# The first layer's mixer output product as three products of high and low parts, by quarters of 256 columns

## The chip, the cores and the metric

The kernel runs on one core of a Trainium2 chip. The core has a matrix engine (TensorE), a vector engine (VectorE), a scalar engine (ScalarE), GpSimd and the DMA queues of SyncE (SP) and ScalarE; each takes its own instructions in order and they wait for each other by semaphores. The metric is the device time of one execution in microseconds. Matmuls write to PSUM, eight banks of 512 float32 columns; VectorE and ScalarE take the results out.

## The reference

A two-layer decoder for 256 tokens of width 1024, all float32. Layer 0 begins with a mixer of two kinds of heads, whose results are joined and mapped by one output projection; then come a normalisation, cross attention into 256 memory tokens, and a mixture of 16 experts. The part that the change touches:

```
o_a = (o * jax.nn.silu(z)).reshape(b, s, DN_WIDTH)                 # 4 heads of 128
o_b = dilated_attention(qd, kd, vd).transpose(0, 2, 1, 3).reshape(b, s, DA_WIDTH)   # 8 heads of 64
y = jnp.concatenate([o_a, o_b], -1) @ w_out                        # (256, 1024) @ (1024, 1024)
h = layer_norm(DEEPNORM_ALPHA * h + y, ln_g[0, 0], ln_b[0, 0])
y = memory_cross_attention(h, mem, w_q, w_kv, w_o)                 # k, v = mem @ w_kv
```

## The kernel before

The program is one list of steps (`trunk_steps`, in segments `a`, `b`, `c` with the two expert phases between them). Every engine walks the whole list in order and does its share of the steps that name it in `TAKES`; a step is known to the others by a counter of its engine. The order of the list is thus the order of every engine's queue. Weights come through a ring of six slots, each of 1024 rows by 512 columns (2 MB), loaded by SP in the order of `stream`; a slot is loaded again when TensorE has done the last step that reads it.

Two forms of product stand side by side. A plain one (`by_token`, `by_feature`) multiplies float32 by float32 with 512 columns at a time. A split one (`by_token_split`, `by_feature_split`, `by_token_gated`) writes each operand as a high part (float32r) and a low part, the rest, and adds up three products of 256 columns: high x low, high x high, low x high. Its weights are split beforehand by a step `w_split`: ScalarE copies the 256 columns into one of two buffers `w_high` (L1165), and VectorE then subtracts this from the slot in place (L1652, `ring_low`). `w_split` waits until the split step before last has been multiplied, as its `w_high` is free then. `with_weight_splits` puts a `w_split` into the list:

```
early = s[0] in ("qkv", "qd") or (len(before) > 1 and not is_split(before[-2]))
ahead = before[-2] if len(before) > 1 and early else before[-1]
out.insert(out.index(ahead), ("w_split", s))
```

Here `before` holds the weight products so far. A split therefore stands directly in front of the last such product, or in front of the one before it where that one is not split itself.

The steps around the change, in the old list: `z 0`, `d_pv 2`, `d_scores 7`, `vnew 1`, `d_pT 6`, `o 1`, `d_probs 7`, `onorm 0`, `osq 1`, `z 1`, `oT 0`, `d_pT 7`, the early part of `y` for token half 0, `onorm 1`, `d_pv 3`, the early part for token half 1, `oT 1`, `y` (half 0, tokens 0), two splits of `mem`, `y` (half 0, tokens 1), split of `xk 0`, `y` (half 1, tokens 0), split of `xk 1`, `y` (half 1, tokens 1), then statistics, reciprocal root (GpSimd) and normalisation of both token halves, then `xk 0`, split of `xk 2`, `xk 1` and so on. `d_pv` is the attention's product with the values, copied by ScalarE (L1102) to `catT`; `oT` transposes the other heads' output on TensorE, copied by VectorE (L1596) to `catT`. `y` multiplies `catT` with a half of the output weights (L2273, L2286, L1804), plain float32 with 512 columns; VectorE adds it to `h` (L1603) and takes statistics (L1604). L1609 to L1617 are the normalisation. `xk` are the keys of the memory tokens, split, copied by ScalarE (L1173). ScalarE's queue issues the loads of the normalisation's gains (L908, `gains`) after `d_pv 3`.

The second layer's mixer has its output product in the split form already: `yq`, four quarters of 256 columns (TensorE L1873 to L1875, VectorE L1778 and L1782), with list `yq 0`, two splits of `mem`, split of quarter 2, `yq 1`, split of quarter 3, `yq 2`, split of the next product, `yq 3`, a further split put there by hand, and the normalisation.

Of the kernel before, what the change touches and what calls it, by code (L numbers as in the profile page):

```python
# [34 lines left out]
F32 = mybir.dt.float32  # L35
# [3 lines left out]
ALU = mybir.AluOpType  # L39
# [3 lines left out]
P = 128  # L43
# [38 lines left out]
def trunk_steps():  # L82
# [25 lines left out]
    def projected(l, s):  # L108
        return [("y", l, s, half, t) for half in range(2) for t in range(2)]

# [28 lines left out]
    for k in range(1, 7):  # L139
# [6 lines left out]
        if k < 6:  # L146
# [26 lines left out]
    a = with_weight_splits(a)  # L173
    a.insert(a.index(("w_split", ("qkv", 0, 1))) + 1, ("params",))
# [13 lines left out]
    "vd": (PE, DVE), "d_scores": (PE, DVE), "d_probs": (ACT, DVE), "d_pT": (PE, ACT), "d_pv": (PE, ACT),  # L188
    "vnew": (PE, ACT), "state": (PE, ACT), "kstate": (PE, DVE), "qstate": (PE, ACT), "o": (PE, DVE),
    "osq": (ACT,), "onorm": (DVE,), "oT": (PE, DVE), "y_first": (PE,), "y": (PE, DVE), "ln_stats": (DVE,), "ln_rstd": (POOL,), "ln_norm": (DVE,),  # L190
# [20 lines left out]
def trunk_kernel(nc, x, mem, ab_w_in, ab_conv_w, ab_a_log, ab_dt_bias, ab_norm_w, ab_w_out, sc_w_in, sc_conv_w,  # L211
# [31 lines left out]
    for n, seg in enumerate(segments):  # L243
        filled = [s for s in seg if PE in takes(s) and s[0] != "y_first"]
# [5 lines left out]
        for s in seg:  # L250
            if s[0] == "y_first":

                y = ("y", *s[1:])
# [32 lines left out]
    def out_slots(w, l, s):  # L286
        for half in range(2):
            if (l, s) == (1, 0):
# [37 lines left out]
    with ExitStack() as ctx:  # L326
# [107 lines left out]
        catT = hn.rearrange("p a b -> p (a b)").rearrange("p (a b) -> p a b", a=KD)  # L434
# [459 lines left out]
        def _(act):  # L894
# [83 lines left out]
            for n, seg in enumerate(segments):  # L978
                if n:
                    experts(n - 1)  # L980
                for step in seg:
# [118 lines left out]
                    elif kind == "d_pv":  # L1100
                        _, hp = step
                        ins = nc.scalar.activation(catT[:, NH + hp, :], psum(step)[:, 0:T], ACTF.Copy)  # L1102
                        done(ins)
                        if hp == 3:

                            act.wait_ge(*at(PE, ("d_scores", NA - 1)))
                            gains(0, 0)
# [25 lines left out]
                    elif kind == "x_split":  # L1133
# [5 lines left out]
                        if source != "x":  # L1139
                            act.wait_ge(*{("mem", 0): at(PE, ("y", 0, 0, 0, 0)), ("xq", 0): at(PE, ("xv", 0, 1, 1)),  # L1140
# [8 lines left out]
                    elif kind == "w_split":  # L1149
# [7 lines left out]
                        if step[1] in (("xk", 0, 0), ("xk", 0, 1)):  # L1157

                            act.wait_ge(*at(PE, ("y", 0, 0, 0, 0)))
# [1221 lines left out]
```

## Time and profile before

| | |
|---|---|
| median of 3 runs | 996.72 us (996.4 to 1000.03) |
| the profiled execution | 1000.09 us, of which its span is 998.5 us |
| TensorE matmul | 948.5 us busy, 95% of the span, 5526 instructions |
| TensorE weight load | 636.8 us, 64% |
| VectorE | 453.8 us, 45%, 779 instructions |
| ScalarE | 277.5 us, 28%, 431 instructions |
| mean granted TensorE clock | 0.986 of full speed |

The page divides the span into 40 slices; the product in question lies in the slices from 168 to 198 us, where TensorE shows 9 tenths and more and the granted clock full speed. In the rows, "idle before" is how long the engine had nothing to do before an instruction, with the one that released it behind the arrow. A float32 matmul is recorded as two matmuls. PE is TensorE, DVE VectorE, ACT ScalarE, ACTq ScalarE's issuing of DMAs.

### The profile page before, as it was taken

To read this page: it belongs to the slowest core of one execution; us is meant where nothing else is said; L and a number is where in the kernel's file an instruction comes from. 1 tells how busy PE (TensorE), PEld (TensorE's weight loads), DVE (VectorE), ACT (ScalarE), POOL (GpSimd) and SP (SyncE) were. 2 spreads that over 40 slices of the span, in tenths; PEclk is the share of its full clock that TensorE was granted. 3 is DMA by queue.
4 is the path that set the end of the run, shared out by engine and by line. 5 is a ranking of instruction groups with operands and counts; after the bars stand their busy time and mean duration, and the time that the engine had idled before them with its cause. 6 is when DMAs were issued, how large, how long until landed. Compare 5 with 4: busy or idle time off the path is not lost.

```text
span 998.5 us, 13727 instructions
## 1 busy us (share of the span) xinstructions
PE 948.5 (95%) x5526; PEld 636.8 (64%) x5526; DVE 453.8 (45%) x779; ACT 277.5 (28%) x431; POOL 33.7 (3%) x51
## 2 busy tenths in 40 slices
PE   7999899999999999999998999999998999999984
PEld 6999885599956634343443899999855443434331
DVE  4765863545344433232221776774345332323216
ACT  4454547234311211111110443434312111111100
POOL 2010420000000000000000000000000000000000
PEclk9989999999999999999999999999998999999998
DMA  9955102454447499999999974409358799999992
GB/s 341 345 189 185 49 2 83 140 203 144 152 171 331 170 408 426 416 424 424 420 424 413 389 294 169 169 6 337 123 241 348 283 423 419 422 426 418 423 428 80
DMA packets 72106, 281.02 MB, mean 281 GB/s; under 512 B 6605, under 2 KB 7029, under 8 KB 51573
## 3 DMA queue, kind: packets, MB, share of 16 engines
q1 hardware_dynamic: 69808, 273.88, 69.4%
q10 hardware_dynamic: 2244, 6.38, 1.7%
q8 instruction: 39, 0.64, 0.3%
q14 instruction: 15, 0.11, 0.0%
HBM read 279.20 MB, written 1.05 MB: 281 GB/s over the span
## 4 chain that ended last, share of the span: by engine, by line
PE 80%; DVE 6%; DMA 5%; SPq 3%; ACT 3%; issue 2%; DVEq 0%; POOL 0%; ACTq 0%
PE ps L1804 38%; PE ps L1919 19%; PE ps L1928 9%; DMA ring<-in_moe_w_down 4%; PE ps L1810 3%; PE ps L1815 2%; PE ps L2286 2%; PE ps L2273 2%; DMA ring<-in_ab_w_in 1%; DVE ring_low L1652 1%; SPq L681 1%; SPq L648 1%; SPq L658 1%; PE ps L1873 1%; PE ps L1874 1%
## 5 line engine op out<-in xcount | busy, mean ns | idle before, releaser
L1804 PE MATMUL ps<-split 128*128 128x256 f32 x1312 | 240.0, 286 | 1.2 <-DVE ring_low L1652 1.2
L1804 PEld LDWEIGHTS ps<-split 128*128 128x128 f32 x1312 | 205.1, 192 | 2.8 <-issue 1.3
L1919 PE MATMUL ps<-ring,hT 128*64 128x512 f32 x640 | 167.7, 593 | 0.0
L1804 PE MATMUL ps<-split,ring_low 128*128 128x256 f32 x496 | 141.4, 285 | 0.0
L1652 DVE TENSOR_TENSOR ring_low<-ring,split 128x2048 fp32r<-128x2048 f32 x45 | 103.2, 2297 | 55.6 <-ACT split L1165 55.5
L1928 PE MATMUL ps<-ring,arena 128*64 128x512 f32 x512 | 113.8, 595 | 6.0 <-DMA ring<-in_moe_w_down 4.3
L1919 PE MATMUL ps<-arena,hT 128*64 128x512 f32 x384 | 111.6, 592 | 5.1 <-issue 5.1
L1165 ACT ACTIVATE split<-ring 128x2048 fp32r<-128x2048 f32 x45 | 85.7, 1910 | 78.4 <-PE ps L1804 51.2
L1317 DVE TENSOR_TENSOR arena<-arena,ps 128x512 f32<-128x512 f32 x16 | 17.2, 1075 | 191.1 <-PE ps L1919 191.1
L1919 PEld LDWEIGHTS ps<-ring,hT 128*64 128x64 f32 x640 | 55.8, 137 | 70.3 <-issue 70.1
L1804 PEld LDWEIGHTS ps<-split,ring_low 128*128 128x128 f32 x496 | 95.5, 193 | 0.0
L1919 PEld LDWEIGHTS ps<-arena,hT 128*64 128x64 f32 x384 | 35.8, 137 | 78.0 <-issue 78.0
L1928 PEld LDWEIGHTS ps<-ring,arena 128*64 128x64 f32 x512 | 35.7, 137 | 73.0 <-issue 69.8
L1271 DVE SCALAR_TENSOR_TENSOR outp_parts<-ps,arena,outp_parts 128x512 fp32r<-128x512 f32 x32 | 24.0, 751 | 89.3 <-ACT outp_parts L944 89.3
L944 ACT ACTIVATE outp_parts<-ps,arena 128x512 fp32r<-128x512 f32 x32 | 22.0, 687 | 109.8 <-PE ps L1928 109.8
L934 ACT ACTIVATE arena<-ps 128x512 f32<-128x512 f32 x16 | 9.6, 599 | 140.4 <-PE ps L1815 140.4
L1804 PE MATMUL ps<-ring_low,split 128*128 128x256 f32 x160 | 45.4, 284 | 0.9 <-DVE ring_low L1652 0.9
L1296 DVE TENSOR_TENSOR h<-h,ps 128x512 f32<-128x512 f32 x64 | 40.4, 676 | 0.7
L1815 PE MATMUL ps<-ident,arena 128*128 128x128 f32 x236 | 34.9, 276 | 5.0 <-DVE arena L1317 2.4
L1810 PE MATMUL ps<-arena 128*128 128x128 f32 x280 | 34.9, 277 | 4.4 <-ACT arena L1077 2.2
L1804 PE MATMUL ps<-outp_parts,marks 128*128 128x512 f32 x128 | 36.1, 413 | 1.7 <-DVE outp_parts L1271 1.7
L932 ACT ACTIVATE arena<-ps 128x512 f32<-128x512 f32 x16 | 9.6, 597 | 98.3 <-PE ps L1919 98.3
(281 smaller groups left out, 1193.8 us busy)
## 6 DMA issues: line engine op xcount, KB each, us to landing
ring<-in_moe_w_down SPq DMA_DIRECT2D x64, 1024.0 KB, 15.8
ring<-in_moe_w_up SPq DMA_DIRECT2D x48, 1024.0 KB, 16.2
ring<-in_moe_w_gate SPq DMA_DIRECT2D x64, 512.0 KB, 14.5
arena<-in_moe_w_gate SPq DMA_DIRECT2D x32, 1024.0 KB, 15.9
ring<-in_xa_w_kv SPq DMA_DIRECT2D x8, 2048.0 KB, 8.6
arena<-in_moe_w_up SPq DMA_DIRECT2D x16, 1024.0 KB, 20.0
ring<-in_ab_w_in SPq DMA_DIRECT2D x6, 2048.0 KB, 16.8
ring<-in_sc_w_in SPq DMA_DIRECT2D x6, 2048.0 KB, 21.9
```

The lines of the kernel that those rows point to most:

```text
L944: nc.scalar.activation(outp_high[:, half * BANK:(half + 1) * BANK], ps[:, O_BANK + half, :], ACTF.Copy, scale=gslot).then_inc(high_out, 1)
L1165: done(nc.scalar.activation(w_high[i % 2], w, ACTF.Copy))
L1271: return V.scalar_tensor_tensor(outp_low[:, c], ps[:, O_BANK + half, :], gslot, outp_high[:, c].bitcast(F32), ALU.mult, ALU.subtract)
L1296: V.tensor_tensor(hv, hv, ps[:, Y_BANK + i, :], ALU.add).then_inc(added, 1)
L1652: done(V.tensor_tensor(low, w, w_high[i % 2].bitcast(F32), ALU.subtract))
L1804: ins = M(dst, a, b, start=i == 0, stop=i == len(pairs) - 1)
L1810: ins = M(dst[:, hd * P:(hd + 1) * P], stationary(hd), moving(hd), start=True, stop=True)
L1815: ins = nc.tensor.transpose(dst[:, i * P:(i + 1) * P], src, ident[:])
L1919: ins = M(b[r, :], xgT[:, k, o + j * SLOTS:o + (j + 1) * SLOTS], w[j][:, k, :], start=k == 0, stop=k == KD - 1)
L1928: ins = M(b[r, :], hidT[:, k, r], slot_of(l, 2, j)[:, k, half * BANK:(half + 1) * BANK], start=k == 0, stop=k == 3)
L2273: ins = M(b, src[:, k, t * P:(t + 1) * P], w[:, k, :], start=k == early(s)[0], stop=False)
L2286: ins = M(b, src[:, k, t * P:(t + 1) * P], w[:, k, :], start=False, stop=k == late[-1])
```

## The change

The output product of layer 0 becomes four steps `yq 0 0` to `yq 0 3`, a quarter of the columns each, in the split form: for each of two token halves and eight row blocks of 128, three matmuls of 256 columns. Its left operand is split as it leaves PSUM: for `oT`, VectorE writes the high part with a multiply by one and the low part with a subtract; for `d_pv`, ScalarE writes the high part and VectorE then subtracts. The high parts lie where `catT` lay, the low ones in the buffer of the gains, so the gain loads are issued later, after `xk 0`. An early part `yq_first` does three row blocks of quarter 0 for both token halves. The first quarter's weights are split by VectorE alone, behind `z 0`; the second's stand behind `oT 1`; the others, and those of `xk`, fall where `with_weight_splits` puts them. The cut diff:

```diff
-          ("o", 1), ("d_probs", 7), ("onorm", 0), ("osq", 1), ("z", 1), ("oT", 0), ("d_pT", 7), ("y_first", 0, 0, 0, 0),
-          ("onorm", 1), ("d_pv", 3), ("y_first", 0, 0, 0, 1), ("oT", 1)]
+          ("o", 1), ("d_probs", 7), ("onorm", 0), ("osq", 1), ("z", 1), ("oT", 0), ("d_pT", 7), ("yq_first", 0, 0),
+          ("onorm", 1), ("d_pv", 3), ("oT", 1)]
...
-    y = projected(0, 0)
-    a += y[:1] + x_split("mem", 0) + y[1:] + ln[:6] + kv[:-1] + ln[6:] + kv[-1:] + x_split("xq", 0) + cross(0)
+    a += [("yq", 0, 0), ("yq", 0, 1)] + x_split("mem", 0) + [("yq", 0, 2), ("yq", 0, 3)] + ln[:6] + kv[:-1] + ln[6:] + kv[-1:] + x_split("xq", 0) + cross(0)
...
     a = with_weight_splits(a)
+    for q, behind in ((0, ("z", 0)), (1, ("oT", 1))):
+        a.remove(("w_split", ("yq", 0, q)))
+        a.insert(a.index(behind) + 1, ("w_split", ("yq", 0, q)))
...
+    if step == ("w_split", ("yq", 0, 0)):
+        return (DVE,)
...
-                        ins = nc.scalar.activation(catT[:, NH + hp, :], psum(step)[:, 0:T], ACTF.Copy)
-                        done(ins)
-                        if hp == 3:
-
-                            act.wait_ge(*at(PE, ("d_scores", NA - 1)))
-                            gains(0, 0)
+                        ins = nc.scalar.activation(cat_high[:, NH + hp, :], psum(step)[:, 0:T], ACTF.Copy)
+                        done(ins)
...
+                        if (l, m) == (0, 0):
+
+                            act.wait_ge(*at(PE, ("yq", 0, 3)))
+                            gains(0, 0)
...
-                        done(V.tensor_copy(catT[:, 0:NH, t * P:(t + 1) * P], psum(step).rearrange("p (a b) -> p a b", a=NH)))
+                        src = psum(step).rearrange("p (a b) -> p a b", a=NH)
+                        c = slice(t * P, (t + 1) * P)
+                        link(V.tensor_scalar(cat_high[:, 0:NH, c], src, 1.0, None, ALU.mult))
+                        done(V.tensor_tensor(cat_low[:, NH:KD, c], src, cat_high[:, 0:NH, c].bitcast(F32), ALU.subtract))
+                    elif kind == "d_pv":
+                        _, hp = step
+                        dve.wait_ge(*at(ACT, step))
+                        done(V.tensor_tensor(cat_low[:, hp, :], psum(step)[:, 0:T], cat_high[:, NH + hp, :].bitcast(F32),
+                                             ALU.subtract))
...
-                        if (l, s) == (0, 0):
-
-                            dve.wait_ge(*at(PE, ("y", 0, 0, 1, 1)))
...
+            def by_token_joined(step, t, ks, start=False, stop=False):
+
+                c = slice(t * P, (t + 1) * P)
+                at_t = ps[:, bank_of[step], t * T:(t + 1) * T]
+                high, low = w_high[split_no[step] % 2], split_cols(step)[2]
+                for k in ks:
+                    M(at_t, cat_high[:, k, c], low[:, k, :], start=start and k == ks[0], stop=False)
+                    M(at_t, cat_high[:, k, c], high[:, k, :], start=False, stop=False)
+                    ins = M(at_t, cat_low[:, (k + NH) % KD, c], high[:, k, :], start=False, stop=stop and k == ks[-1])
+                return ins
...
+                    elif kind == "yq_first":
+
+                        y = ("yq", *step[1:])
+                        for e in takes(("w_split", y)):
+                            pe.wait_ge(*at(e, ("w_split", y)))
+                        pe.wait_ge(*at(DVE, ("d_pv", 2)))
+                        for t in range(NT):
+                            ins = by_token_joined(y, t, early(0), start=t == 0)
+                        done(ins)
+                    elif step == ("yq", 0, 0):
+                        pe.wait_ge(*at(DVE, ("d_pv", 3)))
+                        for t, late in enumerate(((0, 1, 2, 3, 7), (7, 0, 1, 2, 3))):
+                            if t == 0:
+                                pe.wait_ge(*at(DVE, ("oT", 0)))
+                            for k in late:
+                                if t and k == 0:
+                                    pe.wait_ge(*at(DVE, ("oT", 1)))
+                                ins = by_token_joined(step, t, (k,), stop=t == NT - 1 and k == late[-1])
+                        done(ins)
+                    elif kind == "yq" and step[1] == 0:
+                        for e in takes(("w_split", step)):
+                            pe.wait_ge(*at(e, ("w_split", step)))
+                        for t in range(NT):
+                            ins = by_token_joined(step, t, range(KD), start=True, stop=True)
+                        done(ins)
```

## Rows read from the trace of the kernel before

**Rows 1.** Page, costliest groups: count, busy us and mean ns of one, idle before:

```profile
L1804 PE MATMUL ps<-split 128*128 128x256 f32 x1312 | 240.0, 286 | 1.2 <-DVE ring_low L1652 1.2
L1165 ACT ACTIVATE split<-ring 128x2048 fp32r<-128x2048 f32 x45 | 85.7, 1910 | 78.4 <-PE ps L1804 51.2
```

**Rows 2.** Busy time by stretch: stretch, length, PE, PEld, DVE, ACT, POOL, clock, DMA, GB/s:

```profile
168.00:184.00 16.00, 16.00 (x50) 7.47 (x49) 7.14 (x12) 5.74 (x7) 0.00 (x0) 1.00 0.57 198
```

**Rows 3.** Chain of waits: start us, length us, what:

```profile
183.59 46.51 PE ps L1804 x308
```

**Rows 4.** Timeline of TensorE, 166 to 222 us: start us, length us, instruction, count:

```profile
168.25 2.74 PE L2273 MATMUL ps<-ring,hn 128*128 128x512 f32 x6
170.92 0.66 PE L2263 MATMUL ps<-arena 128*64 128x256 f32 x4
...
171.72 2.84 PE L2273 MATMUL ps<-ring,hn 128*128 128x512 f32 x6
174.40 0.60 PE L1815 MATMUL ps<-ident,arena 128*128 128x128 f32 x4
174.84 8.75 PE L2286 MATMUL ps<-ring,hn 128*128 128x512 f32 x20
183.43 13.90 PE L1804 MATMUL ps<-ring,hn 128*128 128x512 f32 x32
196.76 0.80 PE L1804 MATMUL ps<-split 128*128 128x256 f32 x2
```

**Rows 5.** Timeline of VectorE in the second layer's split product, 640 to 690 us:

```profile
644.09 2.35 DVE L1647 TENSOR_TENSOR split<-memT,split 128x1024 fp32r<-128x1024 f32 x2
...
649.18 0.75 DVE L1778 SCALAR_TENSOR_TENSOR h<-h,ps 128x256 f32<-128x256 f32 x2 [0.54 <-PE ps L1875]
649.97 1.29 DVE L1782 BATCH_NORM_STATS2 arena<-h 128x6 f32<-128x512 f32 x2
651.19 2.29 DVE L1652 TENSOR_TENSOR ring_low<-ring,split 128x2048 fp32r<-128x2048 f32 x1
654.94 0.75 DVE L1778 SCALAR_TENSOR_TENSOR h<-h,ps 128x256 f32<-128x256 f32 x2 [1.46 <-PE ps L1875]
...
664.92 0.20 DVE L1609 BATCH_NORM_AGGREGATE arena<-arena 128x2 f32<-128x12 f32 x1
...
668.48 0.68 DVE L1656 COPY arena<-ps 128x512 f32<-128x512 f32 x1
```

**Rows 6.** Timeline of VectorE around the old product, 118 to 222 us:

```profile
158.06 0.56 DVE L1545 TENSOR_TENSOR arena<-ps,shut 128x384 f32<-128x384 f32 x1 [5.18 <-PE ps L2248]
...
168.12 0.69 DVE L1596 COPY hn<-ps 128x512 f32<-128x512 f32 x1 [2.84 <-PE ps L1815]
...
169.44 1.14 DVE L1591 SCALAR_TENSOR_TENSOR arena<-arena 128x128 f32<-128x128 f32 x4
...
191.83 2.27 DVE L1652 TENSOR_TENSOR ring_low<-ring,split 128x2048 fp32r<-128x2048 f32 x1
197.36 0.69 DVE L1603 SCALAR_TENSOR_TENSOR h<-h,ps 128x512 f32<-128x512 f32 x1 [3.26 <-PE ps L1804]
```

**Rows 7.** Timeline of ScalarE and its DMA issues, 118 to 222 us:

```profile
161.24 0.51 ACT L1092 ACTIVATE arena<-arena 128x256 f32<-128x256 f32 x1
...
171.85 0.38 ACT L1102 ACTIVATE hn<-ps 128x256 f32<-128x256 f32 x1 [2.92 <-PE ps L2264]
...
172.24 0.44 ACTq L908 DMA_DIRECT2D gain<-in_ln_b  x1
```

**Rows 8.** Timelines of VectorE and TensorE, 10 to 60 us: a low part and its reader:

```profile
20.28 2.29 DVE L1652 TENSOR_TENSOR ring_low<-ring,split 128x2048 fp32r<-128x2048 f32 x1 [3.46 <-ACT split L1165]
...
22.79 0.48 PE L1804 MATMUL ps<-split 128*128 128x256 f32 x2 [0.67 <-DVE ring_low L1652]
```

**Rows 9.** Busy time by stretch, columns as in group 2, two short stretches:

```profile
328.00:332.00 4.00, 4.00 (x13) 3.18 (x13) 3.07 (x19) 2.16 (x3) 0.00 (x0) 0.58 0.03 6
762.00:764.00 2.00, 1.57 (x8) 1.60 (x8) 1.18 (x2) 0.17 (x1) 0.00 (x0) 0.53 1.03 434
```

More of the change, by code:

```diff
@@ L187 @@
     "vtok": (PE, ACT), "inv_v": (PE, ACT), "inv_u": (PE, DVE), "inv_x": (PE, ACT), "qd": (PE, ACT), "kd": (PE, ACT),
-    "vd": (PE, DVE), "d_scores": (PE, DVE), "d_probs": (ACT, DVE), "d_pT": (PE, ACT), "d_pv": (PE, ACT),
+    "vd": (PE, DVE), "d_scores": (PE, DVE), "d_probs": (ACT, DVE), "d_pT": (PE, ACT), "d_pv": (PE, ACT, DVE),
     "vnew": (PE, ACT), "state": (PE, ACT), "kstate": (PE, DVE), "qstate": (PE, ACT), "o": (PE, DVE),
-    "osq": (ACT,), "onorm": (DVE,), "oT": (PE, DVE), "y_first": (PE,), "y": (PE, DVE), "ln_stats": (DVE,), "ln_rstd": (POOL,), "ln_norm": (DVE,),
+    "osq": (ACT,), "onorm": (DVE,), "oT": (PE, DVE), "y_first": (PE,), "yq_first": (PE,), "y": (PE, DVE), "ln_stats": (DVE,), "ln_rstd": (POOL,), "ln_norm": (DVE,),
     "ln_h": (DVE,), "hn_high": (ACT,), "hn_low": (DVE,), "gain_scale": (ACT,), "xk": (PE, ACT), "xv": (PE, DVE), "xq": (PE, ACT), "xs": (PE, DVE, ACT), "xn": (DVE,), "xp": (PE, DVE),
@@ L243, in trunk_kernel @@
     for n, seg in enumerate(segments):
-        filled = [s for s in seg if PE in takes(s) and s[0] != "y_first"]
+        filled = [s for s in seg if PE in takes(s) and s[0] not in ("y_first", "yq_first")]
         for i, s in enumerate(filled):
@@ L250, in trunk_kernel @@
         for s in seg:
-            if s[0] == "y_first":
-                y = ("y", *s[1:])
+            if s[0] in ("y_first", "yq_first"):
+                y = (s[0].removesuffix("_first"), *s[1:])
                 bank_of[s], before[s] = bank_of[y], before[y]
@@ L1648, in _ @@
                     elif kind == "w_split":
-                        dve.wait_ge(*at(ACT, step))
                         i = split_no[step[1]]
                         n, w, low = split_cols(step[1])
+                        if step[1] == ("yq", 0, 0):
+                            dve.wait_ge(slot_full[n % RING], 16 * fill_no[n])
+                            dve.wait_ge(*at(PE, split_steps[i - 2]))
+                            dve.wait_ge(*at(PE, ("memT", 1, 1)))
+                            link(V.tensor_scalar(w_high[i % 2], w, 1.0, None, ALU.mult))
+                        else:
+                            dve.wait_ge(*at(ACT, step))
                         done(V.tensor_tensor(low, w, w_high[i % 2].bitcast(F32), ALU.subtract))
@@ L1774, in _ @@
                         for t in range(NT):
-                            if q == 0:
+                            if q == 0 and l:
                                 dve.wait_ge(*at(DVE, ("ln_h", l - 1, 2, t)))
@@ L2268, in _ @@
                         _, l, s, half, t = step
-                        pe.wait_ge(*at(ACT, ("xo", l, 1) if s else ("d_pv", 2)))
+                        pe.wait_ge(*at(ACT, ("xo", l, 1)))
                         w = arrived(("y", l, s, half, t))
-                        src = xoT if s else catT
                         for k in early(s):
-                            ins = M(b, src[:, k, t * P:(t + 1) * P], w[:, k, :], start=k == early(s)[0], stop=False)
+                            ins = M(b, xoT[:, k, t * P:(t + 1) * P], w[:, k, :], start=k == early(s)[0], stop=False)
                         done(ins)
@@ L2276, in _ @@
                         _, l, s, half, t = step
-                        if s:
-                            pe.wait_ge(*at(ACT, ("xo", l, XH - 1)))
-                        else:
-                            pe.wait_ge(*at(DVE, ("oT", t)))
-                            pe.wait_ge(*at(ACT, ("d_pv", 3)))
+                        pe.wait_ge(*at(ACT, ("xo", l, XH - 1)))
                         w = arrived(step)
-                        src = xoT if s else catT
                         late = [k for k in range(KD) if k not in early(s)]
                         for k in late:
-                            ins = M(b, src[:, k, t * P:(t + 1) * P], w[:, k, :], start=False, stop=k == late[-1])
+                            ins = M(b, xoT[:, k, t * P:(t + 1) * P], w[:, k, :], start=False, stop=k == late[-1])
+                        done(ins)
[22 more added lines that the diff above has]
+                            ins = by_token_joined(step, t, range(KD), start=True, stop=True)
                         done(ins)
@@ L2289, in _ @@
                         _, l, s, half, t = step
-                        if (l, s) == (0, 0):
-                            src = catT
-                        else:
-                            src = xoT
-                            pe.wait_ge(*at(ACT, ("xo", l, XH - 1)))
-                        by_token(step, src, t)
+                        pe.wait_ge(*at(ACT, ("xo", l, XH - 1)))
+                        by_token(step, xoT, t)
                     elif kind == "hT":
```

19 lines of the change are left out of this document (9 added, 10 removed).

## The prediction

> **What bounds the kernel now.** I began with busy time by stretch. In the stretch where the first layer's mixer output product begins, TensorE is busy 16.00 of 16.00 us at the full granted clock, while VectorE has 7.14 us of work [rows 2]. The chain of waits says the same for what follows: one unbroken run of 308 matmuls from 183.6 us on, with nothing else on it [rows 3]. So here every microsecond taken off TensorE's own work counts in full, as long as nobody makes it wait; and every wait put in counts in full too. Behind the product all DMA issues of the SP queue wait for steps of TensorE, so the rest of the program moves with it.
>
> The timeline of TensorE [rows 4] gives the old product. A float32 matmul of 512 columns is recorded as two matmuls of 0.43 us: 20 of them from 174.84 to 183.43 us. The product is 4 steps x 8 row blocks x 2 = 64 records (12 in the two early parts, 20, and 32), 64 x 0.43 = 27.5 us. Its last result reaches VectorE at 197.36 us [rows 6].
>
> **TensorE's work.** The new product is 4 column quarters x 2 token halves x 8 blocks x 3 = 192 matmuls of 256 columns. Nearest row: the second layer's mixer has the very same step (`yq`, 48 matmuls of this shape from the same kinds of buffer), and its results reach VectorE at 649.18 and 654.94 us [rows 5]: 5.76 us a step, 0.120 us a matmul. 192 x 0.120 = 23.0 us. Term one: 23.0 - 27.5 = **-4.5 us**.
>
> The Trainium skill ("TensorE: Matmul & The Clock Gate", section Back-to-back issue gap) puts 262 cycles of 2.4 GHz, 109 ns, on a matmul of 256 columns. By that rule the 18 early matmuls, the 78 of the first two quarters and the 48 of the last would each end 11 ns sooner ahead of what they release, some 1.6 us in all, and the kernel would come out near 995.2 us. The trace does not agree: it has 120 ns for this step, and the row decides; the rule gets 2 in 100.
>
> **Waits put in.** All engines work through the hand-written list in order, so I followed VectorE's queue through it. Durations used: two accumulations of 128x256 into h, next operation 0.79 us later; two statistics 1.22 us; the two halves of the mem split 2.3 us; the low part of a weight quarter (`w_split` on VectorE) 2.29 us; the whole mean/normalise sequence of two token halves 3.56 us (664.92 to 668.48) [rows 5]; ScalarE's high part of a quarter 1.91 us [rows 1]. Two joints: a TensorE that waited for such a low part starts 0.22 us after it ended (20.28 + 2.29 = 22.57, first matmul 22.79) [rows 8]; and a step's result reaches VectorE 0.18 us after the next step could start, since the last matmul starts 0.12 before that, runs 0.286 [rows 1], and the hand-over takes 0.02.
>
> *Before the product.* The first quarter's split is done by VectorE alone (a multiply by one and a subtract), between `d_probs 6` and `d_pv 2`. VectorE sits idle 5.18 us there [rows 6]; the subtract is 2.29, and the multiply has no row, but not more than a subtract of the same size: at most 4.6 us together, and from below it doesn't matter. Hidden; if the cover were gone, up to 4.6 us. `d_pv` now has a subtract on VectorE of about 0.4 us (half of the pair of 0.75 in [rows 5]). For pair 2 it delays `d_scores 7` by some 0.3 us; what reads that on ScalarE doesn't begin until 161.24 us [rows 7], three microseconds after the scores' first operation began at 158.06 [rows 6]. Hidden, else 0.3.
>
> *At its start.* The early part `yq_first` is 18 matmuls, 2.16 us against 2.67 for the old one of six records (168.25 to 170.92), and the second early part goes. `d_pv 3` keeps its 0.80, the transposes of `oT 1` their 0.44 [rows 4]. VectorE now does two operations on `oT 0` (one cost 0.69 at 168.12), so `onorm 1`, whose last part began at 169.44, ends near 171.3 instead of 170.6 [rows 6]; this is just when `d_pv 3` ends. ScalarE's copy of `d_pv 3`, 171.85 in the old trace [rows 7], comes 0.4 earlier, 171.44 to 171.82; VectorE's low part ends 172.26; the first quarter may start only then, at 172.48. TensorE would have been ready near 171.8. Term two: **+0.7 us**.
>
> *Second quarter.* ScalarE's split follows its copy, to 173.7. VectorE first splits `oT 1` (to 173.65), then takes the low part to 175.99: start possible at 176.21. The first quarter has 30 matmuls left, 172.48 + 3.60 = 176.08. Term three: **+0.1 us**.
>
> *Third quarter.* Its split comes ahead of the second's result in the queue and waits for quarter one alone: done near 180.3, needed at 181.97. No wait.
>
> *Fourth quarter.* The list has `yq 1`, then the two mem splits, then the split of quarter four. From the arrival of quarter two at VectorE (182.15): 0.79 + 1.22 + 2.3 + 2.29 + 0.22 = 6.8 us, start at 188.95. Quarter three ends its issue 5.76 - 0.18 = 5.58 us after that arrival. Term four: **+1.2 us**.
>
> *Behind the product.* `with_weight_splits` puts a split one filled step further ahead only where the step before last is not itself a split one. The old `y` steps were not, so the split of `xk 1` ran at 191.83 us, ahead of the last `y` [rows 6]. The new `yq` steps are, so it falls directly in front of `xk 0`: behind the last accumulation and behind both normalisations. From the arrival of quarter four: 0.79 + 1.22 + 3.56 + 2.29 + 0.22 = 8.08 us. `xk 0`, 48 matmuls of the same width, covers 5.58, as above. Term five: **+2.5 us**. Queued behind this split on VectorE are only the next splits, which ScalarE has ready by then.
>
> *Moved at no cost.* The two gain loads are now issued on ScalarE's queue after `xk 0`, each at most 0.44 us [rows 7], ahead of the split of `xk 2`; that one has the late start of `xk 1` as cover (without it, up to 0.8 us). Their readers come after the cross attention. SP's queue issues the same loads; those that wait for the product's ring slots go out 1 to 3 us sooner and are not read for tens of microseconds. The wait of the normalisation for the last `y` goes, and was met anyway.
>
> **Sum.** -4.5 + 0.7 + 0.1 + 1.2 + 2.5 = 0.0. Checked by times: old `xk 1` starts at 197.36 - 0.18 + 5.76 = 202.9; new `xk 0` starts 188.95 + 5.76 = 194.7, arrival of quarter four 194.9, `xk 1` at 203.0. So +0.1 us: 2.5 us won up to the end of the product, and given back one step later. On the profiled execution's 1000.09 us (998.5 of span) that is 1000.2. That execution lies 0.34% above the median of 996.72, near the highest of the three runs; I move the median by the same 0.1: **996.8 us**.
>
> **The rivals.**
> *The waits don't come* (15 in 100). If the low part of `xk 1` were not late, 2.5 us would stay won, 994.3; with no wait at all 4.4 to 4.5, 992.3. For it: the second layer runs the same product with no gap. Against: there the list puts the critical split behind `yq 3` by hand and ahead of the normalisation, with the mem split one quarter earlier; here neither is so.
> *The clock drops in the gap* (18 in 100), the one on the slower side. One gap of about 2.5 us at TensorE and one of 1.2. After TensorE waited and did narrow work, the granted clock stood at 0.53 in 762 to 764 us, and at 0.58 in 328 to 332 us [rows 9], the lower level of 1.2 GHz for most of it: 4 x 0.42 = 1.7 us lost in the latter, up to about 3 in the former's longer stay. Price 2.4, time 999.2. Against: here wide, dense matmuls stand on both sides of the gap. It decides when the gap before `xk 1` is long enough for the clock to be taken back.
> The Trainium skill ("TensorE: Matmul & The Clock Gate", section HAM oscillation) has the same mechanism, waits between bursts that send the array back to half rate.
> *The product is no cheaper* (2 in 100): were each of the 192 matmuls bound by a weight load of 0.19 us instead of 0.120, it would be 36.5 us, +9, and 1006. The second layer's 5.76 us a step speaks against it.
>
> **How the numbers follow.** My own course has 58 in 100, the shorter pitch 2; the remaining 5 are for run-to-run scatter, since the three runs span 3.6 us. None of the terms, alone or in sum, reaches 0.5% (5 us), which is about what a measurement of this kernel can tell from no change: the largest gain is 4.5, the slower rival 2.4. So same 0.91, faster 0.04 (no waits, and scatter), slower 0.05 (a dearer product, or clock and scatter). The range goes from just under one missing wait, 993.8, to the clock case with some scatter, 1000.3.
>
> **What would show it.** Right: quarters two to four on VectorE 5.76 us apart but for one stretch near 7.0; a gap before `xk 1` of 2.5 us put down to the low part of a split; mixer product's last accumulation near 194.9; `xk 0`'s copy on ScalarE near 200.6 and `xk 1`'s within 0.3 us of the old. Wrong: a pitch other than 0.120, a granted clock under 1 near 203 us, an empty gap, or a split of the first quarter that is still running when `d_scores 7` is due.

## The result and the profile after

The changed kernel ran at 1003.36 us (median of 18 runs, 999.25 to 1007.37); the kernel before, on the same chip in the same rounds, at 998.97 us (18 runs, 994.20 to 1002.43). The ratio is 1.0046, with a 95% interval of 1.0029 to 1.0063: slower by 4.4 us. The prediction was 996.8 with a range up to 1000.3, so the time lies above the range. Of the miss of 6.6 us, 2.25 us are the anchor: the three runs shown at first had a median of 996.72, the eighteen of the same kernel 998.97. The other 4.3 are the change: 4.4 us, where +0.1 was forecast.

The profile page of the changed kernel, its head and two of the costliest groups (rows 1 has them before):

```profile
span 999.6 us, 14005 instructions
PE 946.3 (95%) x5654; PEld 648.1 (65%) x5654; DVE 466.7 (47%) x794; ACT 283.5 (28%) x434; POOL 33.7 (3%) x51
...
L1818 PE MATMUL ps<-split 128*128 128x256 f32 x1312 | 238.9, 285 | 3.2 <-DVE ring_low L1666 3.2
...
L1164 ACT ACTIVATE split<-ring 128x2048 fp32r<-128x2048 f32 x48 | 91.6, 1912 | 92.9 <-PE ps L1818 52.0
```

The split matmuls of the other steps cost what they did (238.9 us against 240.0 in [rows 1]), but the idle time put down to a late low part has gone from 1.2 to 3.2 us. ScalarE has three high parts more (48 for 45); the fourth, of the first quarter, is VectorE's.

**The product itself went as forecast.** VectorE's timeline in the changed kernel, 140 to 215 us (start us, length us, instruction, count, idle before and its releaser):

```profile
151.18 1.22 DVE L1663 TENSOR_SCALAR split<-ring 128x2048 fp32r<-128x2048 f32 x1
152.44 2.29 DVE L1666 TENSOR_TENSOR ring_low<-ring,split 128x2048 fp32r<-128x2048 f32 x1
156.37 0.42 DVE L1606 TENSOR_TENSOR outp_parts<-ps,hn_low 128x256 fp32r<-128x256 f32 x1 [1.64 <-ACT hn_low L1104]
...
166.52 0.69 DVE L1601 TENSOR_SCALAR hn_low<-ps 128x512 fp32r<-128x512 f32 x1 [2.84 <-PE ps L1829]
...
174.68 0.75 DVE L1792 SCALAR_TENSOR_TENSOR h<-h,ps 128x256 f32<-128x256 f32 x2 [0.36 <-PE ps L1913]
...
180.49 0.75 DVE L1792 SCALAR_TENSOR_TENSOR h<-h,ps 128x256 f32<-128x256 f32 x2 [1.51 <-PE ps L1913]
181.28 1.29 DVE L1796 BATCH_NORM_STATS2 arena<-h 128x6 f32<-128x512 f32 x2
182.49 2.34 DVE L1654 TENSOR_TENSOR split<-memT,split 128x1024 fp32r<-128x1024 f32 x2
184.75 2.28 DVE L1666 TENSOR_TENSOR ring_low<-ring,split 128x2048 fp32r<-128x2048 f32 x1
...
193.17 0.75 DVE L1792 SCALAR_TENSOR_TENSOR h<-h,ps 128x256 f32<-128x256 f32 x2 [2.62 <-PE ps L1913]
...
195.28 0.21 DVE L1619 BATCH_NORM_AGGREGATE arena<-arena 128x2 f32<-128x12 f32 x1
...
198.88 2.28 DVE L1666 TENSOR_TENSOR ring_low<-ring,split 128x2048 fp32r<-128x2048 f32 x1
```

The first quarter's split takes 1.22 + 2.29 us and is over at 154.7, with VectorE idle again before 156.37: hidden. Quarters one and two arrive 5.81 us apart. Two and four arrive 12.68 us apart, two steps of 5.76 and 1.16 more: the stall before quarter four, forecast at 1.2. In that stall VectorE does just what was listed: statistics, the two mem splits, and the low part, done at 187.03. The low part that `xk 1` needs starts at 198.88 and ends at 201.16, 7.99 us after the arrival of quarter four (193.17; the forecast's terms make it 7.86). So the gap came too. The forecast's own times can be laid beside these: this trace has `oT 0` on VectorE 1.60 us sooner than the trace before (166.52 against 168.12), and less 1.60 the forecast has quarter two at 180.55, quarter four at 193.3 and the copy of `xk 0` at 199.0. They came at 180.49, 193.17 and 198.88. The copy of `xk 1`, forecast within 0.3 us of the old 208.79 and so near 207.2, came at 208.90. TensorE's waits in the whole program (engine, line, waited for: us in total, times, longest), and its timeline at the two waits:

```profile
PE ps L1818 <- DVE ring_low L1666: 4.0, 4, 2.7
...
PE ps L1911 <- DVE ring_low L1666: 1.0, 1, 1.0
```

```profile
187.18 0.36 PE L1911 MATMUL ps<-ring_low,hn_low 128*128 128x256 f32 x1 [0.96 <-DVE ring_low L1666]
...
201.52 0.77 PE L1818 MATMUL ps<-split 128*128 128x256 f32 x2 [2.67 <-DVE ring_low L1666]
202.08 0.41 PE L1818 MATMUL ps<-split,ring_low 128*128 128x256 f32 x1
```

L1911 is quarter four, 0.96 us idle, L1818 is `xk 1`, 2.67 us idle (forecast 2.5).

**What was not in the forecast's course is behind the gap.** ScalarE's copies of `xk 0` and `xk 1`, first in the kernel before, then in the changed kernel, and busy time by stretch (columns as in rows 2) of the changed kernel:

```profile
203.07 0.60 ACT L1173 ACTIVATE arena<-ps 128x512 f32<-128x512 f32 x1 [18.05 <-PE ps L1804]
...
208.79 0.60 ACT L1173 ACTIVATE arena<-ps 128x512 f32<-128x512 f32 x1 [3.31 <-PE ps L1804]
```

```profile
198.88 0.60 ACT L1172 ACTIVATE arena<-ps 128x512 f32<-128x512 f32 x1 [3.73 <-PE ps L1818]
...
208.90 0.60 ACT L1172 ACTIVATE arena<-ps 128x512 f32<-128x512 f32 x1 [7.17 <-PE ps L1818]
```

```profile
200.00:202.00 2.00, 0.48 (x2) 0.51 (x3) 1.40 (x2) 1.72 (x1) 0.00 (x0) 0.81 1.01 363
202.00:204.00 2.00, 2.00 (x11) 2.00 (x10) 2.00 (x1) 0.00 (x0) 0.00 (x0) 0.50 0.52 201
204.00:206.00 2.00, 2.00 (x16) 2.00 (x16) 0.05 (x1) 0.00 (x0) 0.00 (x0) 0.84 0.00 0
206.00:208.00 2.00, 2.00 (x20) 2.00 (x19) 0.00 (x0) 0.00 (x0) 0.00 (x0) 1.00 0.03 8
```

For comparing kernels I use one stretch, from VectorE's first operation on `oT 0` (168.12 before, 166.52 after) to the copy of the second value step (225.90 and 226.01). It leaves out what differs earlier and later. The last operation of the stretch, in the kernel before and in the changed one:

```profile
225.90 0.69 DVE L1656 COPY arena<-ps 128x512 f32<-128x512 f32 x1 [0.95 <-PE ps L1804]
```

```profile
226.01 0.69 DVE L1670 COPY arena<-ps 128x512 f32<-128x512 f32 x1 [0.95 <-PE ps L1818]
```

The stretch is 57.78 us before and 59.49 after. Less 1.7 for the clock that is 57.8: the work won and the waits put in cancel, as summed. The stretch thus holds +1.7 of the 4.4 us.

### The profile page after: what moved, and what is told of

Same layout as the page of the kernel before. It is cut to its first block, busy times and chain, and to the rows that moved or that the text cites. A ratio compares the mean times of both kernels' runs of the same rounds, so it can differ in the third digit from the quotient of the medians.

```text
span 999.6 us, 14005 instructions
## 1 busy us (share of the span) xinstructions
PE 946.3 (95%) x5654; PEld 648.1 (65%) x5654; DVE 466.7 (47%) x794; ACT 283.5 (28%) x434; POOL 33.7 (3%) x51
## 4 chain that ended last, share of the span: by engine, by line
PE 78%; DVE 8%; DMA 4%; ACT 4%; SPq 3%; issue 2%; POOL 0%; DVEq 0%; ACTq 0%
PE ps L1818 35%; PE ps L1944 19%; PE ps L1953 9%; DMA ring<-in_moe_w_down 4%; PE ps L1829 3%; PE ps L1824 3%; DVE ring_low L1666 2%; PE ps L2297 1%; PE ps L2305 1%; SPq L683 1%; SPq L650 1%; PE ps L1900 1%; SPq L660 1%; PE ps L1887 1%; PE ps L1889 1%
## 5 line engine op out<-in xcount | busy, mean ns | idle before, releaser
L1818 PE MATMUL ps<-split 128*128 128x256 f32 x1312 | 238.9, 285 | 3.2 <-DVE ring_low L1666 3.2
L1818 PEld LDWEIGHTS ps<-split 128*128 128x128 f32 x1312 | 204.3, 191 | 4.3 <-issue 2.8
L1818 PE MATMUL ps<-split,ring_low 128*128 128x256 f32 x496 | 141.0, 284 | 0.0
L1666 DVE TENSOR_TENSOR ring_low<-ring,split 128x2048 fp32r<-128x2048 f32 x49 | 112.4, 2296 | 56.3 <-ACT split L1164 56.1
L1164 ACT ACTIVATE split<-ring 128x2048 fp32r<-128x2048 f32 x48 | 91.6, 1912 | 92.9 <-PE ps L1818 52.0
L1818 PEld LDWEIGHTS ps<-split,ring_low 128*128 128x128 f32 x496 | 95.3, 192 | 0.0
L1818 PE MATMUL ps<-ring_low,split 128*128 128x256 f32 x160 | 45.5, 284 | 0.8 <-DVE ring_low L1666 0.8
L1818 PE MATMUL ps<-outp_parts,marks 128*128 128x512 f32 x128 | 36.1, 413 | 1.7 <-DVE outp_parts L1274 1.7
```

Source lines behind the costliest of these rows:

```text
L1164: done(nc.scalar.activation(w_high[i % 2], w, ACTF.Copy))
L1666: done(V.tensor_tensor(low, w, w_high[i % 2].bitcast(F32), ALU.subtract))
L1818: ins = M(dst, a, b, start=i == 0, stop=i == len(pairs) - 1)
```

## The experiments

Two theories were set against each other. G: the gap costs the clock, and the low part placed late is the whole loss. O: something outside the stretch is lost as well. "Stretch" below is the one just defined, from the trace; a ratio is this kernel's time over that of the kernel before in the same rounds. The diffs are against the changed kernel unless said otherwise.

**The changed kernel again**, four times (e1, e8 and e9 here, e8 with a single time; e16 further below).

> The changed kernel unaltered, for the same chip and rounds as the three beside it. Theory G (the gap ahead of xk 1 and the clock that falls in it make the difference): ratio to before near 1.0046 again, the start of xk 1's copy on ScalarE 10.0 us after that of xk 0's, and a granted clock near 0.5 for about 3 us behind the gap. Theory O (something outside of this stretch costs the larger part): the same ratio, but with the local loss (1.7 us in the first profile) again well under the total.

> The changed kernel again, for a third map. Expected by the gap theory: the fall behind the gap before xk 1 (xk 1's copy 10 us after xk 0's instead of 8.3) as in both maps so far. If the copy comes 8.3 us later here, the fall is a matter of chance; if it comes 11.8 us later, the loss can be two steps of 1.7 us, which would explain why the mean of the runs lost more than the profiles.

> The changed kernel unaltered, to pool with its 27 timed executions so far (mean 1003.7 us, of it 17.2 us lost to the clock; the kernel before 13.4 and 14.2). Theory G alone accounts for 1.8 us over before (0.1 of work, 1.7 for one fall of the clock): if that is all, this chip gives a ratio near 1.002. Theory O: near 1.004 to 1.005 again, with clock losses 3 us above those of before.

e1: 1.0067 (1.0044 to 1.0089); e9: 1.0026 (1.0007 to 1.0046); e8: 998.77 us. e9 lies nearer to G's 1.002 than to O's 1.004 to 1.005, e1 above both. The size of the loss thus moves between sets of rounds by more than one interval. The stretch doesn't: 59.5 to 59.6 us in all of these traces, with the same half clock behind the gap.

**The low part of `xk 1` early** (e2): it goes behind quarter four, ahead of the normalisation.

> The changed kernel with one step of the list moved: the split of xk 1 directly behind yq 3, so that on VectorE it runs ahead of both normalisations. Theory G: the gap of 2.5 us goes, and with it the fall of the clock (1.8 us in the first profile), together some 4.3 us; ratio to before 0.9975 to 1.0000, and xk 1's copy 5.7 us after xk 0's. Theory O: only the gap's own 2.5 us come back, and the ratio stays near 1.002, with the clock full in this stretch all the same.

```diff
+    a.remove(("w_split", ("xk", 0, 1)))
+    a.insert(a.index(("yq", 0, 3)) + 1, ("w_split", ("xk", 0, 1)))
```

Ratio 0.9981 (0.9958 to 1.0004); stretch 55.24 us. ScalarE's copies of `xk 0` and `xk 1`, and busy time by stretch, in this kernel:

```profile
200.34 0.60 ACT L1174 ACTIVATE arena<-ps 128x512 f32<-128x512 f32 x1 [3.74 <-PE ps L1820]
206.06 0.60 ACT L1174 ACTIVATE arena<-ps 128x512 f32<-128x512 f32 x1 [2.88 <-PE ps L1820]
```

```profile
202.00:204.00 2.00, 2.00 (x19) 2.00 (x18) 1.30 (x2) 1.18 (x1) 0.00 (x0) 1.00 0.82 283
```

The copies are 5.72 us apart, TensorE has no gap and full clock. One line of the list moved takes 4.25 us out of the stretch (59.49 to 55.24), about 2.5 of gap and 1.8 of clock. In the time it is more: by the means, e2 took 8.1 us less than e1 in the same rounds (plus or minus 1.8), and it is no slower than the kernel before. So the late low part makes the change worse than no change, though the stretch shows only half of what it cost in that set.

**The gap filled** (e3, again as e10): three float32 matmuls of 512 columns without use, ahead of `xk 1`, keep TensorE busy in the gap.

> The changed kernel with three idle-time matmuls (identity by 512 columns of h, 2.6 us, result unused) between xk 0 and xk 1, so that TensorE works through the gap and xk 1 still starts when its split is done. Theory G: the gap keeps its 2.5 us but the clock stays full, so about 1.8 us come back, ratio near 1.0028, xk 1's copy 8.3 us after xk 0's. A rival in which the clock falls for what lies before the gap, not for the gap: no gain, the copy again about 10 us later. Theory O: ratio near 1.0046 less 1.8 us at most, like G.

> The changed kernel with three matmuls in the gap, again. In its trace the stretch from oT 0 to the second values' copy took only 0.3 us more than before, yet its mean was 3.5 us above before. If that excess was scatter of where the clock falls elsewhere, the ratio now comes near 1.0005; if it belongs to this kernel, 1.003 again.

```diff
+    a.insert(a.index(("xk", 0, 1)), ("warm", 3))
...
-                        for k in range((2, 4, 1)[step[1]]):
+                        for k in range((2, 4, 1, 3)[step[1]]):
                             ins = M(b, ident[:], h[:, 0, 0:BANK], start=True, stop=True)
```

```profile
202.11 0.60 ACT L1173 ACTIVATE arena<-ps 128x512 f32<-128x512 f32 x1 [3.74 <-PE ps L1819]
210.76 0.60 ACT L1173 ACTIVATE arena<-ps 128x512 f32<-128x512 f32 x1 [5.82 <-PE ps L1819]
```

```profile
204.00:206.00 2.00, 1.87 (x12) 1.26 (x11) 1.41 (x2) 0.95 (x1) 0.00 (x0) 1.00 1.00 342
```

(The same two views of e3.) In the trace the half of G on the clock holds: with the wait still there but filled, the clock stays at 1.00, the copies are 8.65 us apart instead of 10.02, and the stretch is 58.10 (58.08 in e10), 1.4 us less. In the time it doesn't: 1.0034 (1.0007 to 1.0061) and 1.0036 (1.0005 to 1.0068), where a stretch of +0.3 us would make 1.0003. Both intervals leave 1.0003 out. Here O has its first support: this kernel loses some 3 us, and only 0.3 of them lie in the stretch. The rival in e3's expectation, a clock that falls for what lies before the gap, is out: what lies before is the same, and the clock stayed.

**The late low part alone, in the kernel before** (e4).

> The kernel before with nothing but the split of xk 1 moved to directly in front of xk 0, behind the normalisations, where the change puts it. By the old times VectorE would finish it at 204.6 us and xk 1 start at 204.8 instead of 202.9. Theory G: a gap of 1.9 us, and if the clock falls in it another 1.8 us: ratio 1.002 without, 1.0037 with the fall. Theory O: 1.002 at most, since the cause is elsewhere in the change.

```diff
+    a.remove(("w_split", ("xk", 0, 1)))
+    a.insert(a.index(("xk", 0, 0)), ("w_split", ("xk", 0, 1)))
```

```profile
202.50 0.60 ACT L1175 ACTIVATE arena<-ps 128x512 f32<-128x512 f32 x1 [18.05 <-PE ps L1806]
211.83 0.60 ACT L1175 ACTIVATE arena<-ps 128x512 f32<-128x512 f32 x1 [6.94 <-PE ps L1806]
```

```profile
206.00:208.00 2.00, 2.00 (x12) 2.00 (x11) 1.22 (x1) 0.00 (x0) 0.00 (x0) 0.50 0.00 0
```

```profile
204.34 0.48 PE L1806 MATMUL ps<-split 128*128 128x256 f32 x2 [1.88 <-DVE ring_low L1654]
```

(ScalarE's copies, a stretch behind the gap and TensorE's wait in e4.) Ratio 1.0045 (1.0020 to 1.0069). Nothing of the product is changed here, and the copies are 9.33 us apart for 5.72: TensorE's wait is 1.9 us, and the granted clock drops behind it as in the changed kernel. The stretch is 61.33 us, +3.55. So the place of the split alone costs the kernel before about what the whole change costs.

**Both splits early** (e5, again as e12): e2, and the mem splits one quarter later, so that the low part of quarter four goes ahead of them.

> The changed kernel with two moves in the list: the split of xk 1 directly behind yq 3, and the two splits of mem behind yq 2 instead of yq 1. Both longer gaps (1.2 and 2.5 us) should go, and only the 0.8 us at the product's start stay: time without clock losses 3.7 us under that of before, and 1.2 us under e2. If only the long gap costs clock, the clock losses are those of before (13.4 us as a mean in the last runs) and the ratio is near 0.996; if the gap of 1.2 us cost clock too, e2 would have shown more than before's losses, and this kernel gains more than 1.2 us on it.

> The changed kernel with both moves again, the candidate that beats both kernels, on another chip and beside the others: ratio 0.9963 as in e5 if its gain of 3.6 us of work holds and the clock adds nothing; above 0.999 if e5 owed its gain to few falls of the clock.

```diff
-    a += [("yq", 0, 0), ("yq", 0, 1)] + x_split("mem", 0) + [("yq", 0, 2), ("yq", 0, 3)] + ln[:6] + ...
+    a += [("yq", 0, q) for q in range(3)] + x_split("mem", 0) + [("yq", 0, 3)] + ln[:6] + ...
```

VectorE's timeline of e5 over quarters two to four:

```profile
178.78 0.75 DVE L1794 SCALAR_TENSOR_TENSOR h<-h,ps 128x256 f32<-128x256 f32 x2 [1.50 <-PE ps L1915]
...
184.53 0.75 DVE L1794 SCALAR_TENSOR_TENSOR h<-h,ps 128x256 f32<-128x256 f32 x2 [1.46 <-PE ps L1915]
185.20 2.35 DVE L1656 TENSOR_TENSOR split<-memT,split 128x1024 fp32r<-128x1024 f32 x2
...
190.29 0.75 DVE L1794 SCALAR_TENSOR_TENSOR h<-h,ps 128x256 f32<-128x256 f32 x2 [0.53 <-PE ps L1915]
```

The quarters are 5.75 and 5.76 us apart: the 1.16 us are gone. Ratios 0.9963 (0.9949 to 0.9977) and 0.9976 (0.9952 to 0.9999), medians 995.71 and 996.51 us; stretch 54.18 and 54.15, 3.6 us under the kernel before. Over the 25 runs of both sets the kernel is 3.6 us faster than the kernel before (plus or minus 1.1), which is what the stretch says. It beats both kernels.

**The split between the two normalisations** (e6): behind the first of them.

> The changed kernel with the split of xk 1 between the two normalisations: the gap shrinks from 2.5 to 0.7 us. A fall of the clock that depends on the length of the gap: few or none, losses near 13.4 us, ratio 1.0046 less 1.8 for the gap and less all the extra clock loss, 0.9985 to 0.9995. A fall that any stop of TensorE there brings: the clock losses stay 3 to 5 us above those of before and the ratio near 1.003.

```diff
+    a.remove(("w_split", ("xk", 0, 1)))
+    a.insert(a.index(("ln_norm", 0, 0, 0)) + 1, ("w_split", ("xk", 0, 1)))
```

```profile
200.17 0.60 ACT L1174 ACTIVATE arena<-ps 128x512 f32<-128x512 f32 x1 [3.73 <-PE ps L1820]
207.01 0.60 ACT L1174 ACTIVATE arena<-ps 128x512 f32<-128x512 f32 x1 [3.99 <-PE ps L1820]
```

```profile
201.02 0.47 PE L1820 MATMUL ps<-split 128*128 128x256 f32 x2 [0.88 <-DVE arena L1622]
```

```profile
202.00:204.00 2.00, 2.00 (x19) 2.00 (x18) 1.40 (x2) 1.02 (x1) 0.00 (x0) 1.00 0.96 352
```

(ScalarE's copies, TensorE's wait and a stretch behind it in e6.) The copies are 6.84 us apart, 1.1 more than without a gap (0.7 was expected); TensorE is recorded idle for 0.88 us, and the clock stays at its full level behind it. Stretch 56.27, ratio 0.9998 (0.9980 to 1.0016). In this trace a gap of this length costs only itself.

**The kernel before, once more** (e7).

> The kernel before again, for a second map of where its clock falls. Expected: no fall between 168 and 300 us; the known ones near 40, 58 to 66, 330, 765 and at the end; perhaps one at the gap of 2.6 us that each expert phase has near its end (535 and 965 us). If those gaps fall here too, the gap before xk 1 is one of a kind that often costs clock; if they never do in this kernel, the change does something to them from afar.

1000.48 us, stretch 57.79 us (57.78 in the first trace). What differed from the first trace lies elsewhere: in an expert phase TensorE stands idle for some 2.6 us with no releaser, near 530 and near 965 us. Behind it the clock falls in some executions. Busy time by stretch, of e7 and then of the changed kernel:

```profile
528.00:532.00 4.00, 3.04 (x10) 1.18 (x12) 0.00 (x0) 0.00 (x0) 0.00 (x0) 0.78 1.01 428
```

```profile
966.00:972.00 6.00, 6.00 (x24) 2.29 (x22) 0.00 (x0) 0.00 (x0) 0.00 (x0) 0.73 1.02 431
```

The fall is there in the traces of the changed kernel, e1, e3, e4, e7, e10, e12 and e13 to e16, and not in those of the kernel before as first shown, e2, e5, e6, e8, e9 and e11: each costs 1.7 us, and no edit is near it. It is not tied to one kernel. But by kernels it stands in 8 of the 10 traces of the changed and the filled kernel (with or without the memset of e13 to e15) and in 3 of the other 8. That is too few to tell scatter from an effect at a distance.

**Work without use in the kernel before, where there is no wait** (e11): four such matmuls of 512 columns ahead of `xk 1`.

> The kernel before with four matmuls of unused result put between xk 0 and xk 1: 3.4 us of dense work, no gap. It shifts all later work against whatever fixes the moments at which the clock can fall. If only added time and local gaps count, ratio 1.0034 and clock losses as before. If a shift by itself costs or saves clock elsewhere, the ratio leaves that by more than its interval, and the clock losses say so.

Ratio 1.0036 (1.0014 to 1.0059); stretch 61.21 us, +3.4, and the time 2.9 us longer (plus or minus 1.4). The copies are 9.14 us apart at full clock. Here the time follows the stretch, so later work that was only shifted lost nothing here.

**Is it the first product?** (e13 to e16) Looking over whole traces, I found the first product of the program, far ahead of every edit, at two lengths. TensorE's timeline of the changed kernel, of e13 and of e14, one row each:

```profile
9.54 9.10 PE L1900 MATMUL ps<-hT,ring 128*128 128x256 f32 x32 [0.98 <-ACT split L1142]
```

```profile
9.48 7.15 PE L1901 MATMUL ps<-hT,ring 128*128 128x256 f32 x32 [0.98 <-ACT split L1142]
```

```profile
9.18 8.93 PE L1901 MATMUL ps<-hT,ring 128*128 128x256 f32 x32 [0.98 <-ACT split L1142]
```

It took 9.1 to 9.4 us in every trace of the unedited changed kernel and 8.9 to 9.1 in e3 and e10, but 7.14 or 7.15 us in the kernels whose time agrees with their stretch. That was a candidate for what O lacked. So one memset without use was added to the changed kernel, on VectorE near 17 us (e13) and, for comparison, ahead of the final normalisation, where it runs twice (e14), and to the filled kernel near 17 us (e15); e16 is the changed kernel once more.

> The changed kernel plus one VectorE instruction of one unused element near 16 us, where VectorE idles: no engine waits for it. The changed kernel's 39 timed executions lost 3.4 us more to the clock than before, its gap accounts for 1.7; and in all its traces the first product took 9.1 us, in the others 7.14. If that excess belongs to the program image and not to the order of its steps, it should go here: clock losses 1.7 us above before, ratio 1.0018, first product 7.14. If it belongs to the change's order, ratio 1.004 and losses 3.4 us above.

> The same with the instruction near the program's end, ahead of the final normalisation. The two theories as for the early one: 1.0018 if the excess belongs to the image, 1.004 if to the order of the steps.

> The changed kernel with three matmuls in the gap, plus the same early instruction. Twice this kernel lost 2.8 us more to the clock than before although its traces show no fall in the stretch. Image theory: losses as before and ratio 1.0003; order theory: 1.0035 again.

> The changed kernel unaltered beside the three, on their chip: ratio near 1.004, clock losses 3.4 us above before, its first product 9.1 us in the trace. It is the yardstick for the others, since chips and hours differ by one or two tenths of a per cent.

```diff
+                V.memset(small[:, 8:9], 1.0)
```

e13 1.0039 (1.0013 to 1.0066), e14 1.0031 (1.0009 to 1.0053), e15 1.0024 (0.9998 to 1.0050), e16 1.0019 (0.9999 to 1.0039). The memset in front does bring the first product back to 7.15 us (7.14 in e15), the one at the end doesn't, by one trace each. (In e13 it runs at 16.84 us, when that product is over at 16.63; so it is not the operation itself that helps, and what does stays open.) The ratios by themselves do not decide: both values expected for e13 (1.0018 and 1.004) and both for e15 (1.0003 and 1.0035) lie within their intervals, and e16 came at 1.0019 where 1.004 was expected. But e13, with the short first product, took 0.9 us more than e16 beside it (plus or minus 2.0), not 2 us less. And in the five traces of the unedited changed kernel VectorE begins on `oT 0` at 166.3 to 167.0 us, no later than in the two of the kernel before (168.12 and 167.63), since fewer falls of the clock stand ahead of it. So those 2 us are hardly what the changed kernel loses beyond its stretch.

**All runs together.** Measured against the 123 runs of the kernel before in the sets of e1 to e16, by means, with 95% bounds that take every run as an independent draw; the stretch is that of the traces; "clock" is how much more of the span is lost to a granted clock under 1 (span times one less the mean granted clock):

| kernel | runs | time, us | stretch, us | clock, us |
|---|---|---|---|---|
| changed (with e13, e14) | 75 | +3.5 ± 0.7 | +1.7 to +1.8 | +2.6 ± 0.9 |
| gap filled (e3, e10, e15) | 34 | +3.0 ± 1.3 | +0.3 | +2.0 ± 1.3 |
| before, split late (e4) | 12 | +4.2 ± 1.6 | +3.6 | |
| before, filled (e11) | 12 | +2.9 ± 1.4 | +3.4 | |
| split between (e6) | 12 | -0.4 ± 1.5 | -1.5 | |
| split early (e2) | 12 | -2.4 ± 1.5 | -2.5 | |
| both early (e5, e12) | 25 | -3.6 ± 1.1 | -3.6 | |

In the last five rows time and stretch agree within their bounds. In the first two they don't: 1.7 and 2.7 us more are lost than the stretch holds. By the "clock" column 0.9 of the former and 2.0 of the latter would be clock, but that column also counts the low level in the program's last 10 us, which differs between traces by up to 1.8 us and need not cost time.

How firm this is differs. The filled kernel lost 3.5, 3.6 and 2.2 us in its three sets (plus or minus 2.0, 2.7 and 2.1), each time more than 0.3. The unedited changed kernel lost 4.6, 5.7, 2.7 and 1.9 us in its four (plus or minus 1.5, 1.4, 1.4 and 1.3), against 1.7 to 1.8 in the stretch: in the last, nothing is left over. The sets differ by more than their bounds, so the ± 0.7 of the pooled row is too narrow.

Where the excess lies the traces show in part. From the end of the stretch to the end of the program the three traces of the filled kernel took 775.0 to 775.6 us, those of the kernel before and of e11 772.6, 773.5 and 772.6. Ahead of the last 30 us the clock's record has 6.8, 8.5 and 6.8 us lost there in the former, 5.1, 6.8 and 5.1 in the latter: one fall more. The seven of the changed order took 770.9 to 774.6 us, and its traces hold little of the excess: the five unedited ones are executions of 1000.9 us in the mean, against 1002.7 for all of its runs. O thus stands for the filled kernel, and for the changed one in the mean; why later work should lose more clock there stays open. A shift of the later work alone does not do it (e11). With the low part moved ahead (e2, e6, e5) no loss is left at all, so in the time the late low part carries all of it.

## Why the prediction missed

- **The anchor.** 996.72, the median of three runs, lay 2.25 us below that of eighteen. The prediction itself had seen that the profiled execution lay near the highest of the three.
- **Term one, -4.5.** Right. The steps are 5.76 us apart (5.81, and 5.75 and 5.76 in e5), so 0.120 us a matmul in these kernels. The 109 ns of the other rule are given in the Trainium skill ("TensorE: Matmul & The Clock Gate", section Back-to-back issue gap) for a matmul by itself; in a stream, it says, the weight loads set the spacing too, and here every matmul has one.
- **Before the product, hidden.** Right; the multiply, bounded by 2.29, took 1.22 us. The subtract of `d_pv` took 0.42 (0.4).
- **Terms two to four, +0.7, +0.1, +1.2.** Right: quarter two arrived within 0.06 us of its forecast time, quarter four came 1.16 late, and the stretch as a whole, less the clock, is 57.8 for 57.78 before.
- **Term five, +2.5.** Right as a gap: the late low part, 2.67 us idle.
- **The choice that failed.** That the clock would stay was the step: the rival "the clock drops in the gap" had 18 in 100, held down by "here wide, dense matmuls stand on both sides of the gap". They do, and the clock fell all the same, in 7 of 7 traces of this order. Dense work before the gap kept nothing; with the gap filled (e3, e10, e15) the clock stayed, so what counted was the gap. With the rival in its place, at the 1.7 us of the cheaper of its two rows (328 to 332 us), the sum is +1.8, which is what the stretch shows. The 2.4 was the middle between the two rows, and too much.
- **What no step held.** The clock alone would have left the time inside the range (996.8 + 1.7 is 998.5), and with the anchor's 2.25 just above it (1000.8). The changed order lost 3.5 us in 75 runs, 1.7 of them beyond the stretch in the mean, and by set between 0.1 and 3.9 for the unedited kernel. The sum had nothing for work behind `xk 1`. The runs show that this loss, too, goes when the late low part goes; how it arises stays open.
- **The sign.** The rival that no wait comes (992.3) was right about what the product is worth: with both splits moved, e5 won 3.6 us, which is -4.5 and the +0.7 and +0.1 that stay. That the list put the splits where they hurt was read correctly from the code, and is why the cheaper product brought nothing.

## What to carry to other kernels

When a product gets cheaper, count the side work that its operands need in the queue of the engine that does it, and place the critical piece by hand: the gain of 4.5 us was given away, but for fractions, by two operations of 2.3 us that stood behind work that could have waited. A stall at TensorE of about 2 us or more can cost its length plus the half clock behind it (here 2.5 + 1.8), even between dense stretches; two short stalls can be cheaper than one long one. And before a few tenths of a per cent are forecast, the anchor needs more than three runs.

## What the runs showed of the chip that was not expected

- TensorE's granted clock fell to the lower level behind an idle time of 2.67 to 2.70 us (7 of 7 traces) and of 1.88 us (e4, 1 of 1), each between dense matmuls, and did not behind 0.88 us (e6) or 0.96 us (quarter four, in every trace that has this wait). Idle times of 2.5 to 2.6 us in the expert phases were followed by a fall in 12 of 36 cases, and in some traces of one and the same kernel but not in others.
- Each of these falls behind the gap cost 1.7 to 1.9 us beside the gap itself. Matmuls of 512 columns without use in the gap kept the clock full there (e3, e10, e15: 1.00).
- The first product took 7.14 or 8.9 to 9.4 us with the granted clock recorded at 1.00 in both; one added memset on VectorE came with the shorter (e13, e15, one trace each), and the cause is open. So that column does not hold every slowness of TensorE near the program's start.
